# Reordered low parts, earlier row multiplies and a moved copy in a one-core attention and expert kernel

**Profiler page.** How to read it: one execution, slowest core, us unless ns; L and a number is a source line. 1 busy time by engine, 2 the same in 40 slices (tenths; PEclk the granted TensorE clock), 3 DMA queues, 4 the chain that set the end, 5 groups by cost and what they waited for, 6 DMA issues and landing times.

```text
span 1402.6 us, 17208 instructions
## 1 busy us (share of the span) xinstructions
PE 1338.2 (95%) x6629; PEld 1100.6 (78%) x6629; DVE 1159.9 (83%) x1071; ACT 983.3 (70%) x992; POOL 47.5 (3%) x66
## 2 busy tenths in 40 slices
PE   7969999999898879999999999999999999999995
PEld 7947888888797678888888888888888887888873
DVE  6466555555656578999999999999999999999996
ACT  6475534433545566888888788888788888888893
POOL 1040000000001110000000000000000000000000
PEclk9999999999999989999999999999999999999998
DMA  7604555545361547999999999999999999999990
GB/s 275 217 3 165 203 197 196 184 181 184 131 221 51 196 149 279 382 419 420 420 403 421 374 423 421 417 397 420 375 422 421 421 398 416 391 406 421 421 417 38
DMA packets 83694, 431.06 MB, mean 307 GB/s; under 512 B 6780, under 2 KB 9892, under 8 KB 40596
## 3 DMA queue, kind: packets, MB, share of 16 engines
q1 hardware_dynamic: 82644, 426.82, 76.7%
q0 software_dynamic: 960, 3.05, 0.7%
HBM read 428.53 MB, written 1.05 MB: 306 GB/s over the span
## 4 chain that ended last, share of the span: by engine, by line
PE 65%; DVE 25%; ACT 5%; issue 4%; DMA 0%; SPq 0%; DVEq 0%; ACTq 0%
DVE w_lo L1100 19%; PE bank L1803 17%; PE bank L1805 17%; PE bank L1804 17%; PE bank L2198 3%; PE bank L2199 3%; ACT w_hi L639 2%; PE bank L1953 1%; PE bank L2178 1%; DVE arena L1658 1%; DVE at_lo L1647 1%; PE bank L2253 1%; PE bank L1912 1%; PE bank L2169 1%; ACT arena L746 1%
## 5 line engine op out<-in xcount | busy, mean ns | idle before, releaser
L1100 DVE TENSOR_TENSOR w_lo<-raw,w_hi 128x2048 fp32r<-128x2048 f32 (+2 forms) x238 | 532.7, 2268 | 37.4 <-ACT w_hi L639 37.1
L639 ACT ACTIVATE w_hi<-raw 128x2048 fp32r<-128x2048 f32 (+2 forms) x238 | 446.8, 1903 | 112.3 <-PE bank L1805 111.9
L1100 DVE TENSOR_TENSOR w_lo<-arena,w_hi 128x2048 fp32r<-128x2048 f32 x168 | 379.0, 2285 | 8.8 <-ACT w_hi L639 8.5
L639 ACT ACTIVATE w_hi<-arena 128x2048 fp32r<-128x2048 f32 x168 | 318.0, 1916 | 37.5 <-PE bank L1805 37.5
L1803 PE MATMUL bank<-w_hi,act_hi 128*128 128x512 f32 (+1 forms) x792 | 311.8, 394 | 6.2 <-DVE act_lo L1221 4.1
L1805 PE MATMUL bank<-w_hi,act_lo 128*128 128x512 f32 (+1 forms) x792 | 306.9, 388 | 0.0
L1804 PE MATMUL bank<-w_lo,act_hi 128*128 128x512 f32 (+1 forms) x792 | 306.5, 387 | 0.0
L1803 PEld LDWEIGHTS bank<-w_hi,act_hi 128*128 128x128 f32 x792 | 150.3, 190 | 37.7 <-DVE act_lo L1221 5.0
L2198 PE MATMUL bank<-w_hi,act_hi 128*128 128x512 f32 x448 | 178.5, 399 | 0.3 <-DVE w_lo L1100 0.3
L2199 PE MATMUL bank<-w_lo,act_hi 128*128 128x512 f32 x448 | 175.2, 391 | 0.0
L1805 PEld LDWEIGHTS bank<-w_hi,act_lo 128*128 128x128 f32 x792 | 150.1, 190 | 30.9
(11 more groups left out here) (249 smaller groups left out, 1368.4 us busy)
## 6 DMA issues: line engine op xcount, KB each, us to landing
arena<-in_moe_w_down_dram SPq DMA_DIRECT2D x58, 1024.0 KB, 8.3
raw<-in_moe_w_gate_dram SPq DMA_DIRECT2D x57, 1024.0 KB, 7.7
raw<-in_moe_w_up_dram SPq DMA_DIRECT2D x57, 1024.0 KB, 8.2
arena<-in_moe_w_gate_dram SPq DMA_DIRECT2D x55, 1024.0 KB, 8.0
arena<-in_moe_w_up_dram SPq DMA_DIRECT2D x55, 1024.0 KB, 8.4
raw<-in_moe_w_down_dram SPq DMA_DIRECT2D x54, 1024.0 KB, 8.2
raw<-in_ffn_w_gate_dram SPq DMA_DIRECT2D x14, 1024.0 KB, 6.0
raw<-in_ffn_w_up_dram SPq DMA_DIRECT2D x14, 1024.0 KB, 5.2
```

The lines of the kernel that those rows point to most:

```text
L639: nc.scalar.activation(w_hi[:, ring, :, 0:width], src[:, :, 0:width], ACT.Copy).then_inc(cut_hi, 1)
L1100: nc.vector.tensor_tensor(w_lo[:, ring, :, 0:width], raw_at(h)[0][:, :, 0:width], w_hi[:, ring, :, 0:width].bitcast(F32), ALU.subtract).th ...
```

**Old kernel.**

| | before |
|---|---|
| time, median of 3 runs | 1405.44 us (1405.32 to 1406.58) |
| the profiled execution, its own time | 1404.34 us |
| its span | 1402.6 us |
| PE busy | 1338.2 us (95%) |
| DVE busy | 1159.9 us (83%) |
| ACT busy | 983.3 us (70%) |
| POOL busy | 47.5 us (3%) |
| chain that ended last | PE 65%; DVE 25%; ACT 5%; issue 4%; DMA 0% |

**Task.**

```python
for i in range(DEPTH):                      # DEPTH = 2
    h = rmsnorm(x, g[0])
    proj = h @ w_in                         # layer 0: windowed attention, 12 heads
    ...                                     # layer 1: differential attention, 6 heads
    mem_out = memory_attention(qm, mk, mv)  # 4 heads of 64
    o = jnp.concatenate([mix, mem_out], axis=-1) @ w_out
    x = x + rmsnorm(o, g[1])
    h = rmsnorm(x, g[2])
    if i % 2 == 0:
        f = swiglu(h, ffn_w_gate[j], ffn_w_up[j], ffn_w_down[j])      # 1024 -> 3584 -> 1024
    else:
        f = moe_swiglu(h, w_router, w_gate, w_up, w_down)             # top 2 of 8 experts
    x = x + rmsnorm(f, g[3])
```

**Change tried.**

- At the three places VectorE makes the low parts of tile 0 earlier. Ahead of the feed-forward both calls of `tile_los` for tile 0 stand before tile 1's `tile_sum`, and ScalarE makes all eight high blocks before it squares tile 1. At the way out of the feed-forward the first call stands before the last of the four additions of `add_down`. Ahead of the router the first call stands before tile 1's sum.
- GpSimd multiplies `x_sb` by the gain as soon as the tile's residual is there, and ScalarE applies the root factor behind it. Before, it was the other way round. The load of gain 4 moves behind the multiplies.
- VectorE makes the high part of the ten blocks that are not of kind B (its copy, then its subtraction), and ScalarE's copy is dropped. The semaphore `blk_hi` becomes `head_out` and counts the blocks of kind B alone.

```diff
@@ -279,14 +279,14 @@
         scored, neg_max, exped, inverted = sem("scored"), sem("neg_max"), sem("exped"), sem("inverted")
         scaled0, scaled1, combined = sem("scaled0"), sem("scaled1"), sem("combined")
         prob_turned, probT, pv_done = sem("prob_turned"), sem("probT"), sem("pv_done")
-        blk_hi, blk_done, sq_summed = sem("blk_hi"), sem("blk_done"), sem("sq_summed")
+        head_out, blk_done, sq_summed = sem("head_out"), sem("blk_done"), sem("sq_summed")
         sub_ms, sub_root, sub_spread = sem("sub_ms"), sem("sub_root"), sem("sub_spread")
         sub_y, sub_hi, sub_lo = sem("sub_y"), sem("sub_hi"), sem("sub_lo")
         out_sq = sem("out_sq")
         tile_out, tile_sq, tile_turned = sem("tile_out"), sem("tile_sq"), sem("tile_turned")
         tile_hi, tile_done = sem("tile_hi"), sem("tile_done")
         ffn_scaled, b_scaled, moe_scaled = sem("ffn_scaled"), sem("b_scaled"), sem("moe_scaled")
-        rows_scaled = sem("rows_scaled")
+        rows_gained = sem("rows_gained")
         diag_set, scale_spread, scale_copied = sem("diag_set"), sem("scale_spread"), sem("scale_copied")
         lam_red, lam_exp = sem("lam_red"), sem("lam_exp")
 
@@ -616,11 +616,12 @@
             attention(1)
             pool.wait_ge(pv_done, len(GROUP_OF))
             nc.gpsimd.memset(y_moe[:, :, :], 0.0).then_inc(y_acc, 1)
-            load_gain(4)
+
             pool.wait_ge(g_in[1], 32)
             for t in range(TT):
-                pool.wait_ge(rows_scaled, t + 1)
-                nc.gpsimd.tensor_tensor(tok[:, t, :], tok[:, t, :], g_row[:, 1, :], ALU.mult).then_inc(rows_done, 1)
+                pool.wait_ge(res_done, 2 * TT + t + 1)
+                nc.gpsimd.tensor_tensor(tok[:, t, :], x_sb[:, t, :], g_row[:, 1, :], ALU.mult).then_inc(rows_gained, 1)
+            load_gain(4)
 
             pool.wait_ge(g_in[0], 48)
             pool.wait_ge(y_final, 1)
@@ -761,16 +762,14 @@
                 u, complete = block_of(GROUP_OF[v])
                 if not complete:
                     return
-                act.wait_ge(pv_done, v + 1)
-                src = bank[4 + u % 2][:, 0:T]
                 if GROUPS[GROUP_OF[v]][0] == "B":
+                    act.wait_ge(pv_done, v + 1)
+                    src = bank[4 + u % 2][:, 0:T]
                     h = u - 8
                     if h >= 2:
                         act.wait_ge(sq_summed, h - 1)
                     nc.scalar.activation(o_raw[:, h, :], src, ACT.Copy)
-                    nc.scalar.activation(sq[:, h % 2, :], src, ACT.Square).then_inc(blk_hi, 1)
-                else:
-                    nc.scalar.activation(act_hi[:, u % 8, :], src, ACT.Copy).then_inc(blk_hi, 1)
+                    nc.scalar.activation(sq[:, h % 2, :], src, ACT.Square).then_inc(head_out, 1)
 
             def attention(phase):
 
@@ -872,10 +871,9 @@
             tile_squares(A_OUT[1], 0)
             root_of(0, 1)
             cut(FFN_H + 1)
-            tile_his(0, 0, range(4))
+            tile_his(0, 0, range(KC))
             tile_squares(A_OUT[1], 1)
             root_of(1, 2)
-            tile_his(0, 0, range(4, KC))
             tile_his(0, 1, range(KC))
             cut(FFN_H + 2)
             for t in range(TT):
@@ -937,8 +935,9 @@
 
             def scale_rows(t):
                 act.wait_ge(moe_scaled, t + 1)
-                nc.scalar.activation(tok[:, t, :], x_sb[:, t, :], ACT.Copy,
-                                     scale=moe_rstd[:, t:t + 1]).then_inc(rows_scaled, 1)
+                act.wait_ge(rows_gained, t + 1)
+                nc.scalar.activation(tok[:, t, :], tok[:, t, :], ACT.Copy,
+                                     scale=moe_rstd[:, t:t + 1]).then_inc(rows_done, 1)
 
             squares_of(x_sb, 0, spare)
             tile_his(2, 1, range(4))
@@ -1280,7 +1279,9 @@
                 if GROUPS[GROUP_OF[v]][0] == "B":
                     return
                 else:
-                    dve.wait_ge(blk_hi, u + 1)
+
+                    dve.wait_ge(pv_done, v + 1)
+                    chained(nc.vector.tensor_copy(act_hi[:, u % 8, :], bank[4 + u % 2][:, 0:T]))
                     nc.vector.tensor_tensor(act_lo[:, u % 8, :], bank[4 + u % 2][:, 0:T],
                                             act_hi[:, u % 8, :].bitcast(F32), ALU.subtract).then_inc(blk_done, 1)
 
@@ -1443,10 +1444,10 @@
             tile_sum(A_OUT[1], 0)
             tile_residual(A_OUT[1], 0)
             cut(FFN_H + 1)
+            tile_los(0, 0, 0)
+            tile_los(0, 0, 1)
             tile_sum(A_OUT[1], 1)
-            tile_los(0, 0, 0)
             tile_residual(A_OUT[1], 1)
-            tile_los(0, 0, 1)
             tile_los(0, 1, 0)
             tile_los(0, 1, 1)
             cut(FFN_H + 2)
@@ -1476,9 +1477,8 @@
                 inverse_of(0, 1)
                 residual(0)
 
-            add_down(NCH - 1, FFN_H + 41, {1: first_tile})
+            add_down(NCH - 1, FFN_H + 41, {1: first_tile, 2: lambda: tile_los(1, 0, 0)})
             dve.wait_ge(y_added, 4 * NCH + 1)
-            tile_los(1, 0, 0)
             y_gains(1, 1, y)
             mean_of_squares(1)
             tile_los(1, 0, 1)
@@ -1518,8 +1518,8 @@
             tile_sum(B_OUT[1], 0)
             tile_residual(B_OUT[1], 0)
             cut(MOE_H + 1)
+            tile_los(2, 0, 0)
             tile_sum(B_OUT[1], 1)
-            tile_los(2, 0, 0)
             tile_residual(B_OUT[1], 1)
             tile_los(2, 0, 1)
             mean_of_squares(0)
@@ -1937,7 +1937,7 @@
                     pe.wait_ge(probT, v + 1)
                     if u >= 2:
 
-                        done, n = (blk_hi, u - 1) if u - 2 >= 8 else (blk_done, u - 1)
+                        done, n = (head_out, u - 1 - 8) if u - 2 >= 8 else (blk_done, u - 1)
                         pe.wait_ge(done, n)
                 for kt in range(TT):
                     for v in pair:
@@ -1968,7 +1968,7 @@
                 if GROUPS[g][0] != "B":
                     return
                 h = GROUPS[g][1]
-                pe.wait_ge(blk_hi, 8 + h + 1)
+                pe.wait_ge(head_out, h + 1)
 
                 nc.tensor.matmul(bank[7][0:B_HEADS, 0:T], one_col[:, B_HEADS - h:2 * B_HEADS - h], sq[:, h % 2, :],
                                  start=(h == 0), stop=(h == B_HEADS - 1)).then_inc(sq_summed, 1)
```

**Effect.** New time over old: 0.9923, so faster.

The changed kernel takes 1394.03 us (median of four executions, 1393.86 to 1395.01) against 1405.38 us before (also four executions), which is 11.4 us less. The estimated ratio is 0.9923, 95% interval 0.9911 to 0.9935. The profiled execution has a span of 1392.2 us, against 1402.6 us.

A forecast was written before the change was run, and what follows sets the result against it. TensorE was taken as the limit over the whole span, but waiting for small VectorE and ScalarE work at the changed places. 2.2 + 0.6 + 0.6 + 2.7 + 0.5 + 1.2 = 7.8 us gave 1397.6 us, range 1394.5 to 1402.0.

The forecast's parts named there:

- Attention: In attention, mainly the first: ten copies of 0.38 us leave ScalarE, partly overlapped, and VectorE gains the work; 1.2 us saved.
- Into the feed-forward: Into the feed-forward: earlier low parts start TensorE about 1.5 us sooner at full clock, until tile 1's residual limits; 2.2 us.
- Out of the feed-forward: Out of the feed-forward: of 1.94 us idle, 0.6 us saved, since the residual and a weight cut hold TensorE again.
- The router's stall: Router: VectorE operations of 0.91 and 2.12 us return to 0.17 when GpSimd's multiplies move ahead of routing; 2.7 us saved.
- The residual ahead of the router: Ahead of the router: low parts' 1.12 us leave the path to tile 1's residual; 0.6 us of it stays saved.
- the danger that I had named: Slower case, chance 0.03: GpSimd's multiplies delay VectorE before the router, 4.7 us, and attention lengthens 3 us; about 1408.5 us.
- The other half of that danger: In attention: the copies added to VectorE lengthen it by 3 us, part of the slower case with chance 0.03.
- The clock: Router: a shorter TensorE pause gives perhaps 0.5 us; into the feed-forward, full clock is kept within that term's 2.2 us.

**Why the prediction was right in direction and too small.**

The forecast was 1397.6 us, as a sum of 7.8 us, with a range of 1394.5 to 1402.0 us; the kernel takes 1394.03 us, 11.4 us less than before, and 0.5 us below that range. The main cause is small work that other engines did, or blocked, while TensorE waited, at four places; the terms below that are waits add up to 6.1 us (1.6 + 1.0 + 0.3 + 2.7 + 0.5). Most of the other 5.3 us is clock, as far as the runs show: TensorE spends less of the kernel at 1.2 GHz, in part because the stall that was taken away had made it pause at the router. The mean granted clock is 0.992 in six executions of the changed kernel and 0.987 in 26 of the one before.

**The waits, mostly right.**

- Attention: I counted 1.2 us for ten copies of 0.38 us that leave ScalarE. It is 1.6 us, from the first scores to the first matmul behind attention (42.88 to 41.28 us). The copy stood on the chain once per pair of heads, and VectorE does it at a time when it had waited for ScalarE. With the copies alone put back, the stretch up to the seventh group of value matmuls is as long as before (38.57 against 38.55 us; 37.23 us with the change).
- Into the feed-forward: I counted 2.2 us; it is 2.6. The pause of TensorE went from 2.19 to 0.59 us, and the residual of tile 1 is the next limit, as forecast. But only 1.0 us of it is the wait: with the old order put back, in an execution at full clock, the stretch was 1.6 us shorter than in the kernel before all the same.
- Out of the feed-forward: I counted 0.6 us, since tile 1's residual and the weight cut on VectorE would hold TensorE again. They do, in pauses of 1.45 and 1.20 us, and up to the matmul that follows the cut the gain is 0.66 us (10.47 to 9.81 us from tile 0's transposes). Up to the second slab of the projections 0.3 us of it is left: behind the cut the changed kernel had half clock, where the kernel before had full clock, and took 9.87 us instead of 9.53.
- The router's stall: I counted 2.7 us, and two VectorE operations did fall from 0.91 and 2.12 to 0.17 us each, 2.7 us together. With the late multiply alone put back they took 1.28 and 2.11 us again, and the kernel 1400.03 us. With GpSimd's late instruction in the form of one factor per partition over half of the columns, an operation of the same kind beside it took 0.17 us. The Trainium skill, "SBUF — State Buffer", section "SBUF: two separate sides", says of the port pair that the two engines share that a VectorE operation with two SBUF inputs and a GpSimd operation that reads SBUF lock it against each other, and that the one that comes later "fully blocks" for the whole instruction. The trace agrees for the multiply of two tensors, since the 2.12 us ended at 513.76 and the multiply at 513.72. It does not for the multiply by one factor, which reads SBUF too: the VectorE operation beside it kept its 0.17 us.
- The residual ahead of the router: I counted 0.6 us; it is 0.5. The low parts left (1.04 us shorter with the late multiply put back), and 0.54 us came in, since VectorE's sum of one element took 0.70 us beside the moved multiply. This is all that came of the danger that I had named, that the multiplies hold up VectorE there for up to 4.7 us. The first one began beside a weight cut of VectorE, which kept its 2.29 us, and it was the multiply that got longer (4.34 us instead of 2.36); then it ran beside low parts that VectorE reads from PSUM, and those took 1.13 us as before. The other half of that danger, longer attention by VectorE's added copies, did not come: attention got 1.6 us shorter.

**The clock, the step that failed.** My sum had 0.5 us for clock at the router, and some in the term into the feed-forward. I read it as a cost that belongs to one pause and goes with it. The traces show a larger sum, about 5 us, and ties that are tight at the router and loose elsewhere. In the kernel before TensorE ran at 0.72 of full speed at 128 to 134.2 us, at 0.53 at 502 to 509 us, at 0.72 at 516 to 522 us and at 0.72 at 1382 to 1388 us. In the changed kernel the first and the last of these stretches are at 1.00, and 494 to 514 us is at 0.91. The router's head gained 5.0 us, of which 3.2 are the waits above, so 1.8 are left for the clock, where I had 0.5. There the clock hangs on VectorE's stall: sixteen transposes that nobody reads fill TensorE's time during the routing, and with the stall they ran out, TensorE paused for 3.74 us and ran the matmuls behind it partly at half clock. With the late multiply alone put back the pause was 4.12 us, with 0.51 of full speed from 507 to 514 us; in the six traces without the stall there is no such pause. With only the form of GpSimd's late multiply changed in the kernel before, the head took 21.02 us instead of 25.58 (20.55 with the whole change).

The end of the experts gained 1.6 us, though nothing was changed there: sixteen matmuls after pauses of the same two lengths (1.95 and 0.93 us before, 1.97 and 0.93 after) took 5.13 us from the first start to the last before, and 3.54 after. At 17 to 21 us it is the changed kernel that runs at 0.58 and loses 1.5 us, on the same work. In these two traces the clock's part is thus 1.6 us into the feed-forward, 1.8 at the router and 1.6 at the end, less 1.5 at the start: 3.5 us beside the 6.1 us of waits, of the 10.0 us by which the last scatter starts sooner.

So away from the router a half-clock stretch is a chance with a price. The same pause of 2.19 us was followed by half clock in the kernel before and by full clock in a kernel with the old order put back; ten executions of that one kernel go from 1395.36 us at a clock of 0.991 to 1403.88 us at 0.984. A line through all ten gives about 1 us for each 0.001 of mean clock; over the 0.0046 between the mean clocks (0.9871 and 0.9917) it gives about 4.6 us, an estimate, against the 5.3 us that the waits leave. The Trainium skill, "TensorE: Matmul & The Clock Gate", section "Part 1: The HAM clock gate", says that the window in which the gate looks at TensorE's activity is free-running and is not reset by a kernel's start. The traces fit that: the same work at 17 to 21 us had 1.00 in one execution and 0.58 in another.

**What stays open.** The 0.3 us gained in the second attention and its output (108.45 to 108.13 us) are within what that stretch scatters: in the six other traces it took 107.8 to 108.9 us. Which of the remaining pauses raise the number of half-clock stretches is not settled. Putting the old order of the low parts back costs about 2.7 us at equal mean clock (spans of 1390.7 and 1393.4 us, both at 0.993, the second with its two pauses into and out of the feed-forward filled), yet the median with the old order alone is 6.7 us higher. Transposes in those two pauses gave full clock there and a median of 1398.87 instead of 1400.71 us, but the intervals of the two overlap. Whether it is the form of GpSimd's instruction or its smaller size that spares VectorE was not separated.

**What to carry to other kernels.**

Where a fast engine waits at a hand-over, put the work that it needs ahead of the work that only the next step needs, and look at which wait ends last afterwards: that one, here a residual and a weight cut, sets the gain. Keep GpSimd's multiplies of two SBUF tensors away from chains of tiny VectorE operations that read two SBUF operands, or time them beside VectorE work that reads PSUM. A pause of TensorE of about 2 us also carries a chance of a half-clock stretch, which cost up to 1.6 us here, so a kernel with fewer pauses can gain more than its waits; compare medians of several executions with their mean clock, since one trace shows only one draw. Where work that nobody reads fills TensorE's wait, see whether it lasts as long as the wait: here a stall of 2.7 us on VectorE outlasted it, and with its removal that stage gained more than the stall.

**What the hardware showed that was not expected.**

- The same pause, 2.19 us, was followed by a granted clock of 1.2 GHz in one execution and of 2.4 GHz in another, and one kernel's ten executions spread by 8.5 us with their mean clock.
- GpSimd's multiply by one factor per partition (1.56 us for 128x512) left a VectorE operation with two SBUF operands at its 0.17 us, and made one 0.35 us; its multiply of two tensors stretched such operations to 2.1 us, and one of a single element to 0.70 us.
- From 364 to 386 us seven traces in which TensorE's longest pause was 1.4 to 2.0 us had a clock of 0.92; the one in which transposes had filled it, and the longest was 1.2 us, had 1.00.
